# Experts' weights in 2-MB pieces with 16-KB runs, in six places and two used once, in place of sixteen of 1 MB

## The diff under test

A piece of gate or up weights is now 2 MiB: half of an expert's matrix, 8 rows of 512 floats for each partition in one run of 16 KB. The first 2 MiB of down weights are one piece too, and to have 16-KB runs there the row of w_down on partition p is no longer f x 128 + p but j x 256 + 2p + f; so the columns of the product are put in that order by DVE, in two instructions with a strided output. The second half of the down weights comes as four pieces of 1 MiB (two experts, two parts), with 8-KB runs and semaphores of their own (`tail_pieces`, `tail_landed`).

A pair has 12 numbered pieces of 2 MiB (10 and 11 are the tail) and there are six places: ring 4 and 5, x_t, two in region_e (which is region_b and conv_sq in one), ring 0 and 1, ring 2 and 3. Two more (region_cd and region_a) are used once a layer. All hold as many bytes as before. `ring_free` counts 2 a step of sixteen matmul pairs, 10 a turn; the first release of a turn comes after 32 matmuls in place of 16. The tail is issued when the first half of up is done, and PE waits for its two halves one by one. All early loads of the second layer wait for the end of the down part.

```diff
-    EXP_SLOTS = 2 * RING
-    PAIR_PIECES = 24
-    FIRST = 4
+    EXP_SLOTS = RING
+    PAIR_PIECES = 12
+    FIRST = 2
...
-        w_gate_v = w_gate.rearrange("l e (p j k) f -> (l e) p j (k f)", p=P, k=4)
-        w_up_v = w_up.rearrange("l e (p j k) f -> (l e) p j (k f)", p=P, k=4)
-        w_down_v = w_down.rearrange("l e (f p) d -> (l e) p f d", p=P)
+        w_gate_v = w_gate.rearrange("l e (p j k) f -> (l e) p j (k f)", p=P, k=8)
+        w_up_v = w_up.rearrange("l e (p j k) f -> (l e) p j (k f)", p=P, k=8)
+        w_down_v = w_down.rearrange("l e (j p f) d -> (l e) p j (f d)", p=P, f=2)
...
+        exp_slot = [ring[:, 4:6, :].rearrange("p a c -> p (a c)"), x_t[:, :]]
+        exp_slot += [region_e[:, n * 2 * PIECE:(n + 1) * 2 * PIECE] for n in range(2)]
+        exp_slot += [ring[:, n:n + 2, :].rearrange("p a c -> p (a c)") for n in (0, 2)]
+        first_slot = [region_cd[:, :], region_a[:, 1792:1792 + 2 * PIECE]]
...
-                elif l and n < 2:
-                    sp.wait_ge(ring_free.sem, counted + (n + 11))
                 elif l:
                     sp.wait_ge(down_done.sem, pairs0 * 4)
...
+            def tail_pieces(counted, experts):
+
+                sp.wait_ge(ring_free.sem, counted + (PAIR_PIECES + RING))
+                for part in range(2):
+                    for e in range(2):
+                        cols = slice(part * D, (part + 1) * D)
+                        src = w_down_v[bass.ds(experts[e], 1), :, 1, cols].rearrange("a p d -> (a p) d")
+                        sp.dma_start(exp_slot[4 + e][:, cols], src).then_inc(tail_landed[2 * part + e].sem, 16)
+
             def first_pair(counted, experts, l):
...
-                for n in range(4, 9):
-                    sp.wait_ge(ring_free.sem, counted + (n + 4))
+                for n in (2, 3):
+                    sp.wait_ge(ring_free.sem, counted + (9 + 2 * (n - 2)))
                     expert_piece(n, experts, first_home(n))
                 sp.wait_ge(proj_done.sem, proj_done.at(l, 2 * (N_IN + N_OUT)))
-                expert_piece(9, experts, first_home(9))
+                expert_piece(4, experts, first_home(4))
                 sp.wait_ge(ln_done.sem, ln_done.at(l, 4))
...
             def expert_pair(counted, turn, experts):
 
-                for n in range(PAIR_PIECES):
+                for n in range(PAIR_PIECES - 2):
                     if n >= EXP_SLOTS:
-                        sp.wait_ge(ring_free.sem, counted + (n + 1))
-                    elif n < EXP_SLOTS - 2:
-                        sp.wait_ge(ring_free.sem, counted + (n + 1 + PAIR_PIECES - PAIR_COUNTED))
+                        sp.wait_ge(ring_free.sem, counted + (n + 1 + RING))
+                    elif n < 4:
+                        sp.wait_ge(ring_free.sem, counted + (n + 9))
                     else:
                         sp.wait_ge(down_done.sem, turn * 4)
                     expert_piece(n, experts, (exp_slot[n % EXP_SLOTS], exp_landed[n % EXP_SLOTS]))
+                tail_pieces(counted, experts)
...
-                            m.then_inc(*((ring_free.sem, 2) if j < 3 else (gateup_done.sem, 1)))
+                            m.then_inc(*((ring_free.sem, 2) if j == 0 else (gateup_done.sem, 1)))
...
-                        n = 16 + 2 * f
-                        here(n)
-                        here(n + 1)
+                        n = 8 + f // 2 * 2
+                        if f == 0:
+                            here(n)
+                            here(n + 1)
+                        for e in range(2) if f >= 2 else ():
+                            pe.wait_ge(tail_landed[2 * (f - 2) + e].sem, turns * 16)
...
-                        if f < FC - 1:
+                        if f == 1:
                             m.then_inc(ring_free.sem, 2)
...
-                    tt(hid_n, bank[3][:, :], act_n, ALU.mult).then_inc(hid_ready.sem, 1)
+                    for a in range(2):
+                        cols = slice(a * 2 * P, (a + 1) * 2 * P)
+                        m = tt(hid_n[:, cols].rearrange("p (f q) -> p q f", f=2),
+                               bank[3][:, cols].rearrange("p (q f) -> p q f", f=2),
+                               act_n[:, cols].rearrange("p (q f) -> p q f", f=2), ALU.mult)
+                    m.then_inc(hid_ready.sem, 1)
```

More of the change, by code:

```diff
@@ L335, in trunk @@
         ring_free = signal("ring_free", 0)
-        landed = [signal(f"landed{i}", 0) for i in range(2 * RING)]
+        landed = [signal(f"landed{i}", 0) for i in range(RING)]
+        exp_landed = [signal(f"exp_landed{i}", 0) for i in range(EXP_SLOTS)]
+        tail_landed = [signal(f"tail_landed{i}", 0) for i in range(4)]
         first_landed = [signal(f"first_landed{i}", 1) for i in range(FIRST)]
@@ L604, in first_pair @@
                 sp.wait_ge(ln_done.sem, ln_done.at(l, 4))
-                for n in (14, 15):
-                    expert_piece(n, experts, first_home(n))
[L607 to L612, removed]
+                expert_piece(7, experts, first_home(7))
@@ L614, in expert_pair @@
+                sp.wait_ge(logit_done.sem, logit_done.at(l, 1))
+                expert_piece(5, experts, first_home(5))
+                for n in (8, 9):
+                    sp.wait_ge(ring_free.sem, counted + (n + 5))
+                    expert_piece(n, experts, first_home(n))
+                tail_pieces(counted - FIRST, experts)
             def expert_pair(counted, turn, experts):
-                for n in range(PAIR_PIECES):
+                for n in range(PAIR_PIECES - 2):
                     if n >= EXP_SLOTS:
-                        sp.wait_ge(ring_free.sem, counted + (n + 1))
-                    elif n < EXP_SLOTS - 2:
-                        sp.wait_ge(ring_free.sem, counted + (n + 1 + PAIR_PIECES - PAIR_COUNTED))
+                        sp.wait_ge(ring_free.sem, counted + (n + 1 + RING))
+                    elif n < 4:
+                        sp.wait_ge(ring_free.sem, counted + (n + 9))
@@ L665, in _ @@
                             sp.wait_ge(o_ready.sem, o_ready.at(l, 2))
-                        for m in ((), (0, 1), (2, 3), (12, 13))[j]:
+                        if j:
+                            m = (0, 1, 6)[j - 1]
                             expert_piece(m, early, first_home(m))
@@ L716, in _ @@
                 pairs0 = pairs1 if l else 0
[L717 removed]
+                uses = l * MIX_USES
                 def arrived(n, before_):
@@ L1192, in pair_turn @@
                 def pair_turn(q, first=False, last=False):
-                    uses_e, uses_o = (l + 1) * MIX_USES + q * 2, q * 2
+                    uses, turns = q * 2, q + 1
                     if l or not first:
-                        uses_e, uses_o = pe.snap(uses_e), pe.snap(uses_o)
+                        uses, turns = pe.snap(uses), pe.snap(turns)
                     def weights(n):
@@ L1201, in here @@
                     def here(n):
-                        slot, again = n % EXP_SLOTS, n // EXP_SLOTS
+                        slot = n % EXP_SLOTS
                         if first and n < EXP_SLOTS:
@@ L1208, in here @@
                             pe.sem_inc(exp_landed[slot].sem, 16)
+                        elif slot >= 4:
+                            pe.wait_ge(exp_landed[slot].sem, turns * 16)
                         else:
-                            pe.wait_ge(exp_landed[slot].sem, ((uses_o if 2 <= slot < 8 else uses_e) + (again + 1)) * 16)
+                            pe.wait_ge(exp_landed[slot].sem, (uses + (n // EXP_SLOTS + 1)) * 16)
                     for w in range(2):
-                        for j in range(4):
-                            n = 8 * w + 2 * j
+                        for j in range(2):
+                            n = 4 * w + 2 * j
                             here(n)
                             here(n + 1)
[L1217 to L1220, removed]
+                            for kk in range(8):
+                                k = 8 * j + kk
+                                if w == 0 and k % 4 == 0:
+                                    pe.wait_ge(gather_read.sem, gather_read.at(q, k // 4 + 1))
                                 for e in range(2):
@@ L1223, in pair_turn @@
                                     m = pe.matmul(bank[2 + w][rows, :],
-                                                  xg_half[k // 8][:, k % 8 * P + rows.start:k % 8 * P + rows.stop],
+                                                  xg_half[j][:, kk * P + rows.start:kk * P + rows.stop],
                                                   weights(n + e)[:, kk * PANEL:(kk + 1) * PANEL],
@@ L1265, in pair_turn @@
                                 m = pe.matmul(bank[4 + c][rows, :], hid_t[:, f, rows],
-                                              weights(n + e)[:, c * PANEL:(c + 1) * PANEL],
+                                              weights(n + e)[:, f % 2 * D + c * PANEL:
+                                                                           f % 2 * D + (c + 1) * PANEL],
```

23 lines of the change are left out of this document (9 added, 14 removed).

## The program it belongs to

```python
def grouped_moe(h, router_w, router_bias, w_gate, w_up, w_down):
    t = h.reshape(-1, D)
    ...                     # scores, 1 of 4 groups, top 2 of its 4 experts: gates (256 x 16)
    a = jnp.einsum('td,edf->etf', t, w_gate)      # w_gate, w_up: 16 x 2048 x 512
    u = jnp.einsum('td,edf->etf', t, w_up)
    hidden = jax.nn.silu(a) * u * gates.T.astype(t.dtype)[..., None]
    out = jnp.einsum('etf,efd->td', hidden, w_down)   # w_down: 16 x 512 x 2048
```

## Baseline

| | us |
|---|---|
| median of 3 runs | 2031.7 (2031.01 to 2033.49) |
| the profiled execution | 2031.13 |
| its span, first to last instruction | 2029.4 |
| PE busy | 1944.1 (96%) |
| DVE busy | 602.4 (30%) |
| mean granted clock of TensorE, share of full speed | 0.994 |
| bytes moved by DMA | 539.09 MB, mean 266 GB/s |

### Profiler output for the unedited kernel

The page is one execution under the profiler, slowest core; times in us unless marked ns, Lnnn a source line. Parts: engine busy times, 40 slices in busy tenths (PEclk is TensorE's granted clock), DMA queues, the critical chain, the costliest instruction groups (busy, mean ns, idle before and its releaser), DMA issues.

```text
span 2029.4 us, 26939 instructions
## 1 busy us (share of the span) xinstructions
PE 1944.1 (96%) x11025; PEld 1121.7 (55%) x11025; DVE 602.4 (30%) x1259; ACT 326.6 (16%) x604; POOL 17.0 (1%) x110
## 2 busy tenths in 40 slices
PE   8999999999999999999899999999999999999995
PEld 4688866664644434344448888566546444434432
DVE  1235334541601111011332534355324011111105
ACT  1104220110311101111111231201103111111112
POOL 3000000000000000000000000000000000000000
PEclk9999999999999999999999999999999999999998
DMA  7534343227599999999945333422276999999995
GB/s 239 166 125 145 104 145 105 63 68 307 180 410 422 422 422 421 422 422 421 387 132 187 125 125 125 144 64 84 83 312 261 404 421 422 421 422 422 422 421 229
DMA packets 128837, 539.09 MB, mean 266 GB/s; under 512 B 15856, under 2 KB 20464, under 8 KB 78320
## 3 DMA queue, kind: packets, MB, share of 16 engines
q1 hardware_dynamic: 128752, 537.86, 68.1%
HBM read 535.73 MB, written 2.10 MB: 265 GB/s over the span
## 4 chain that ended last, share of the span: by engine, by line
PE 67%; DMA 28%; DVE 3%; issue 1%; SPq 1%; ACT 0%; DVEq 0%
PE bank L774 20%; PE bank L763 17%; DMA ring<-in_w_down_dram 15%; DMA ring<-in_w_up_dram 13%; PE bank L1223 9%; PE bank L1265 5%; PE bank L1034 3%; PE bank L798 3%; PE bank L1168 2%; PE bank L702 1%; PE bank L910 1%; SPq L594 0%; DVE stats L1863 0%; PE bank L1005 0%; PE bank L1011 0%
## 5 line engine op out<-in xcount | busy, mean ns | idle before, releaser
L763 PE MATMUL bank<-x_t,ring 128*128 128x256 f32 x1536 | 343.0, 382 | 0.0
L763 PEld LDWEIGHTS bank<-x_t,ring 128*128 128x128 f32 x1536 | 288.1, 190 | 48.6 <-issue 11.2
L774 PE MATMUL bank<-ring,x_t 128*128 128x512 f32 (+1 forms) x640 | 259.6, 558 | 2.6 <-DMA ring<-in_w_in_dram 2.2
L774 PEld LDWEIGHTS bank<-ring,x_t 128*128 128x128 f32 x640 | 118.6, 191 | 114.9 <-issue 107.3
L2028 DVE TENSOR_TENSOR region_a<-bank,region_a 128x512 f32<-128x512 f32 x16 | 11.1, 692 | 566.2 <-PE bank L1223 566.2
L774 PE MATMUL bank<-ring,mix_acc 128*128 128x512 f32 x384 | 176.2, 600 | 1.4 <-ACT mix_acc L1444 1.4
L1223 PE MATMUL bank<-ring,region_a 128*64 128x512 f32 x704 | 159.6, 596 | 13.1 <-DMA ring<-in_w_up_dram 13.1
L1168 PEld LDWEIGHTS bank<-prob_t,x_nat 128*128 128x128 f32 x1024 | 115.5, 192 | 12.0 <-issue 11.4
L1265 PE MATMUL bank<-ring,region_a 128*64 128x512 f32 x512 | 115.2, 594 | 6.7 <-DMA ring<-in_w_down_dram 6.7
L1168 PE MATMUL bank<-prob_t,x_nat 128*128 128x128 f32 x1024 | 118.6, 277 | 0.0
L1265 PE MATMUL bank<-region_b,region_a 128*64 128x512 f32 x384 | 113.3, 596 | 1.6 <-ACT region_a L1490 1.6
(11 more groups left out here) (378 smaller groups left out, 1889.2 us busy)
## 6 DMA issues: line engine op xcount, KB each, us to landing
ring<-in_w_up_dram SPq DMA_DIRECT2D x88, 1024.0 KB, 19.5
ring<-in_w_in_dram SPq DMA_DIRECT2D x80, 1024.0 KB, 5.0
ring<-in_w_down_dram SPq DMA_DIRECT2D x64, 1024.0 KB, 23.4
region_b<-in_w_gate_dram SPq DMA_DIRECT2D x48, 1024.0 KB, 19.6
region_b<-in_w_down_dram SPq DMA_DIRECT2D x48, 1024.0 KB, 20.6
ring<-in_w_gate_dram SPq DMA_DIRECT2D x36, 1024.0 KB, 22.8
ring<-in_w_out_dram SPq DMA_DIRECT2D x32, 1024.0 KB, 5.1
x_t<-in_w_up_dram SPq DMA_DIRECT2D x32, 1024.0 KB, 19.1
```

The source lines that it names most:

```text
L763: m = pe.matmul(b[c // 2][:, (c % 2) * T:(c % 2 + 1) * T], w[:, kk, c * P:(c + 1) * P], xT[:, k, :], start=(k == 0 and c % 2 == 0), stop=( ...
L774: m = pe.matmul(b[t][:, 0:width], lhs[:, k, t * P:(t + 1) * P], w[:, kk, 0:width], start=(k == 0), stop=(k == KC - 1))
```

## Forecast, written ahead of the run

Expert-weight transfers were taken to bound the expert stage, PE having 5.6 us of slack a turn. Per layer 3.46 + 2.65 - 4.5 = +1.6 us, +3.2 for two, gave 2034.9 us; range 2027 to 2044.5.

## Timing with the edit

About level: a run takes 0.29% more time than it did.

The new kernel takes 2037.25 us (median of 13 runs, 2034.56 to 2039.18), the kernel before beside it 2030.98 (13 runs). The ratio is 1.0029, with a 95% interval of 1.0022 to 1.0036: 5.9 us slower by the ratio (6.3 by the medians), where 3.2 slower was forecast. That is inside the range and beyond the 0.2% that was called "no change".

The account below looks back on a forecast made before the run.

Parts of the forecast that it names:

- Term 1: Second turn's gate part: first release comes after twice the matmuls, so the stream restarts later, +3.46 us a layer.
- Term 3: Long-run stream after the restart: 16-KB runs raise the rate to 428.1 GB/s, -4.5 us a layer.
- Term 2: Layer's last turn: more PE work remains after the last up pieces land, +2.65 us a layer.
- the two pauses: Around the second turn's start: nothing issued until 579.1 us, then the queue dry until the restart near 610.8.
- what was lost ahead of that point no longer counts: At the second turn's restart: the stream resumes 3.46 us later at the same byte, whatever earlier pauses lost.
- Rival C: Queue runs dry each turn: 1 us lost in each of 6 turns, +7.6 a layer, 2046.9 us; chance 0.08.
- its cover could be lost no further, for PE's chain is now the whole of it: Layer's end: transfer no longer hides PE's work, so 2.65 us grows only if the down part must wait.
- DVE's edit: Product in two strided instructions: +0.15 us in the first turn, 0.7 at worst; covered in turns 2 to 8.

Follow-up runs that it names:

- first experiment: New kernel with the same 2-MB issues, but each gate, up or down issue takes two 8-KB runs a partition, not one of 16 KB: 2045.22 us, ratio 1.0071.
- the halves' finer release: New kernel with up's second half in four 1-MB pieces, released as well as awaited by halves: 2031.15 us, ratio 1.0000; with the wait alone by halves, 1.0008.
- the first turn's early count: Kernel with halves and fills in every turn, plus the first turn counting 4 in ring_free after up's first half: 2031.07 us, ratio 0.9996; without it 0.9998.
- fourth experiment: New kernel with up's second half in four 1-MB pieces awaited by halves, but released as in the new kernel: 2033.08 us, ratio 1.0008.
- tenth experiment: New kernel with seven filling matmuls ahead of the last turn's last up step, one and two in the first turn's pause: 2032.82 us, ratio 1.0012.
- sixth experiment: Kernel before with DVE's product in two strided-output instructions and down rows reordered to fit, still 1-MB pieces: 2031.47 us, ratio 1.0000.
- second profile: New kernel unchanged, run and profiled again beside two later runs on the same chip: 2036.68 us, ratio 1.0031 against the kernel before.

## Looking back

### Why the prediction was right, and where it was off

The landing of the last up pieces splits a layer into the part of terms 1 and 3 and the part of term 2. In layer 2 of the kernel before it is this wait's end:

```profile
1979.40 3.65 PE L1223 MATMUL bank<-x_t,prob_t 128*64 128x512 f32 x16 [1.41 <-DMA x_t<-in_w_up_dram]
```

**Term 3, the rate: right.** 36.8 ps a byte and 9.1 ns a run, drawn from the 2-KB and 8-KB rows, gave 428.1 GB/s and 58.9 us; the windows have 427 to 429 and 58.88. The first experiment shows that the run, not the issue, carries the fixed part. The rule of the Trainium skill (DMA: Bandwidth & Descriptors, Rules for kernel authors: 128 partitions and at least 1 MiB per DMA for maximum bandwidth) would have given no gain: here 1-MiB issues of 8-KB runs stay at 422 and 2-MB issues of 8-KB runs too, while 16-KB runs reach 428. The measurement decides: length of run counted beyond the size of the DMA.

**Term 1, the later restart: the place was right, its size slightly high.** SP's issues after, answering to the earlier trace rows, and the windows around the restart in layer 1:

```profile
558.11 0.80 SPq L593 DMA_DIRECT2D region_e<-in_w_down_dram  x2
565.82 2.42 SPq L602 DMA_DIRECT2D ring<-in_w_down_dram  x4
579.12 0.35 SPq L593 DMA_DIRECT2D ring<-in_w_gate_dram  x1
...
609.58 0.33 SPq L593 DMA_DIRECT2D ring<-in_w_up_dram  x1
```

```profile
579.00:581.00 2.00, 1.01 (x9) 0.71 (x7) 1.09 (x4) 0.42 (x1) 0.00 (x0) 1.00 0.88 238
581.00:583.00 2.00, 1.77 (x9) 0.63 (x11) 0.00 (x0) 0.78 (x4) 0.00 (x0) 1.00 0.87 348
...
591.00:593.00 2.00, 2.00 (x12) 0.70 (x10) 0.00 (x0) 0.34 (x1) 0.00 (x0) 1.00 0.81 279
...
611.00:612.00 1.00, 1.00 (x8) 0.34 (x6) 0.00 (x0) 0.00 (x0) 0.00 (x0) 1.00 0.86 344
```

The issues stand within 1 us of where the forecast had them (558.0, 564.9, 579.1, 609.1), and the two pauses too. A third one, at 591 to 593 us (279 GB/s), it didn't have: the issue that it put near 588 comes at 588.50, and the stream falls short behind it. The pause at the restart is short, 0.2 us in layer 1 and 0.9 in layer 2 (303 and 360 GB/s in 1611 to 1615 us), so the pauses ahead of it set the stream almost as much, and "what was lost ahead of that point no longer counts" holds only just. That fits the little that the halves' finer release bought (1.6 us, with 2.0 expected), though neither this step nor the one of the first turn's early count is resolved.

**Terms 1 and 3 together** bring the last up pieces' landing to 976.70 - 551.06 = 425.64 us after the first gate matmul, 427.15 before: 1.5 earlier, where the forecast said 1.04. In layer 2 it is 1978.30 - 1552.31 = 425.99 for 1979.40 - 1551.28 = 428.12, 2.1 earlier. So the sum was high by 0.5 and 1.1 us in these terms. By the middle turns, 58.88 us for 59.65 with 20 MiB in long runs, term 3 is an estimated 4.8 a layer in place of 4.5; the rest, 0.2 and 0.8, is term 1.

**Term 2, the longer end: right.** 976.70 to 1002.89 is 26.19 us, forecast 26.2, for 23.55 before. PE has no wait for DMA in it. The fourth experiment takes it back: 1.0008 for 1.0029. A cleaner measure is its profile: its layers take 452.02 and 452.73 us with falls of 1.6 and 1.7 on the path. Less those falls, they are together 2.5 us under the tenth experiment's 451.91 and 452.06, which have none, and 2.6 was expected.

**Rival C, the queue dry each turn:** no middle turn shows it; the share stays at 1.01 and the period at 58.88.

**What the forecast lacked** is the step "its cover could be lost no further, for PE's chain is now the whole of it". Coarser pieces lengthen PE's wait ahead of the last up step from 1.31 us to 2.70, and behind 2.70 the clock falls in some turns. The same edit that exposed PE's chain at the end made the chain 1.4 to 1.7 us longer in some executions. With that taken away the change costs 0.12% in the tenth experiment (2.4 us, and 1.7 by the medians and by the times of the layers), and the forecast's +3.2 is 1.5 above that 1.7, by what terms 1 and 3 were high by. With it the change costs 5.9, and the forecast is 2.7 below. The profiled execution shows how the two errors met: its layers are 3.5 us longer than before, of which 1.8 are the three terms and 1.7 the one fall on the path. That the forecast's 3.2 lies so near is luck in this part. The steps it had were sized to within about 1 us each, and with the missing one the time went past the 0.2% within which it was thought likeliest to stay.

**DVE's edit** cost 0.36 us instead of 0.15 in the first turn, within the bound of 0.7, and the sixth experiment finds no effect on the whole.

**Open:** the profiles show one drop on the path in each of two executions, 1.4 and 1.7 us, but the median falls by 3.9 when the ends and the first turn are filled. Both profiled executions lie below the medians of their runs (by 2.7 and 1.3 us), so the typical one may have more drops on the path than these show; that isn't shown. The mean granted clock of the runs doesn't settle it: the first profiled execution has 0.991 where the median of its runs is 0.989, the second has 0.988 like the median of its own. In the second profile layer 2's stream is also 1.2 us later than in the tenth experiment, with the same PE times in its first turn, and I have no cause for that.

### What to carry to other kernels

In a stage bound by transfers, price a larger piece by three things: the rate from the length of the run, the first release after the queue runs dry, and what PE must still do after the last landing that it has to wait for. Make the pieces large in the middle and small where the stage starts and ends; a place that is refilled first and awaited last is the one to split. And when a wait of PE grows, look at the granted clock behind it. Fill the wait only on the path: here fills in a layer's first and last turn gained 3.9 us, and fills in the middle turns gained nothing that was measured.

### What was not expected of the hardware

Behind one wait of PE of 1.7 us the granted clock stayed at 1.00 (790 to 794 us in the new kernel's first profile). Behind 2.70 us it was at its lower level for about 3.5 us in some turns (the one at 800.04) and stayed at 1.00 in others with the same wait (the one at 976.70). The drop cost 1.4 to 1.7 us a time. And the time of a run is one number for both sizes of issue: 24 MiB in runs of 8 KB took 59.65 us with issues of 1 MiB and 59.66 with issues of 2 MiB, some 310 ns a run on each of 16 engines.
